# Output projection of a hybrid streaming layer: the 32 sample rows computed in four column tiles and routed first

## The diff under test

The sample rows leave the units. Their products are made in four calls of `sample_out`, each 16 plain float32 matmuls of 128 columns whose four 32-column weight tiles stand side by side (`LANES` = 4) and write 32 rows each of one PSUM bank, from `m_s` = `m_hi` + `m_lo` and the unsplit `raw` weights. The calls sit behind `pb[8]` and inside the first three units. VectorE adds the four groups to `x2`. Routing goes sample, tile 0, 1, 2, 3 (`ROUTED`); tile 3, 128 rows, is the last and is turned and put through the logits in halves. Half of unit 1 is computed within unit 0; the second low part of `w_out` moves from behind `pb[13]` to behind `pb[15]`; VectorE overwrites a `raw` buffer only after `sample_out` has read it. The high and low parts of expert 0's first weights (`early`) move from units 6 and 7 to units 2 and 3. `x_first` is split in pieces between the steps of the last routing.

```diff
-WO_ORDER = [(0, 0), (1, 0), (2, 0), (0, 1), (1, 1), (2, 1), (3, 0), (3, 1), (4, 0), (4, 1)]
+WO_ORDER = [(0, 0), (1, 0), (2, 0), (0, 1), (1, 1), (2, 1), (3, 0), (3, 1)]
+SAMPLE = NTILE - 1
+ROUTED = [SAMPLE, 0, 1, 2, 3]
...
-        h2_u = at("h2_u", AT_H + 15232, [P, KC // 2, NT])[0:TS, :, 0:2 * P]
+        h2_u = at("h2_u", AT_H + 15232, [P, KC // 2, NT])[:, :, 0:2 * P]
...
+        hook(pb[7], "m_sample", 0)
+        hook(pb[8], "srow", 0)
+        hook(pb[15], "m_sample", 1)
+        hook(pb[15], "wo_low", 1)
+        end = NTILE - 1
+        inside = {(wo[0], 3): [("srow", 1)], (wo[1], 5): [("srow", 2)], (wo[2], 1): [("srow", 3)],
+                  (wo[3], 2): [("turn", 0)], (wo[3], 6): [("logits", 0)], (wo[4], 2): [("rank", 0)],
+                  (wo[4], 3): [("turn", 1)], (wo[4], 6): [("logits", 1)], (wo[5], 2): [("rank", 1)],
...
+                  (wo[7], 3): [("turn", (end, 0))], (wo[7], 6): [("logits", (end, 0))]}
+        for what in (("x_first", (0, 0, 6)), ("turn", (end, 1)), ("x_first", (0, 6, 8)), ("x_first", (3, 0, 2)), ("logits", (end, 1)),
+                     ("x_first", (3, 2, 8)), ("idle", 8), ("rank", end), ("idle", 4), ("x_first", (end, 0, 8)), ("totals", 0)):
+            hook(wo[7], *what)
...
                 if seq == 4:
-                    sp.wait_ge(s_unit, wo[8] + 1)
-                    sp.wait_ge(s_xg[0], 16)
+                    sp.wait_ge(s_unit, wo[6] + 1)
                 elif seq == 8:
-                    sp.wait_ge(s_unit, wo[9] + 1)
+                    sp.wait_ge(s_unit, wo[7] + 1)
...
-            pool.wait_ge(s_unit, wo[7] + 1)
+            pool.wait_ge(s_unit, wo[4] + 1)
             pool.dma_start(xg_first, x_rows[0:CAP].rearrange("p (c n) -> p c n", c=KC // 2)).then_inc(s_xg[0], 16)
...
+            def sample_out(k):
+
+                pe.wait_ge(s_ms, 1 + k % 2)
+                pe.wait_ge(s_raw[WO_RAW[k]], 16)
+                for c in range(KC // 2):
+                    for g in range(LANES):
+                        last = pe.matmul(ps[TS * g:TS * g + TS, 3, P * (k // 2):P * (k // 2) + P], m_s[:, KC // 2 * (k % 2) + c],
+                                         raw[WO_RAW[k]][:, 512 * c + P * g:512 * c + P * g + P], start=k % 2 == 0 and c == 0, stop=k % 2 == 1 and c == KC // 2 - 1)
+                last.then_inc(s_srow, 1)
...
-                if u in (wo[0], wo[3]):
-                    pe.wait_ge(s_elo, 2 * b + 2)
+                if u == wo[0]:
+                    pe.wait_ge(s_elo, 1)
+                elif u == wo[3]:
+                    pe.wait_ge(s_elo, 4)
...
+                    steps = [(a, bank, c) for c in range(KC)]
+                    if u == wo[0]:
+                        emptied(pe, u - 2)
+                        steps[4:4] = [(1, bank_of[wo[1]], c) for c in range(4)]
+                    elif u == wo[1]:
+                        steps = steps[4:]
...
             def wo_apart(k):
 
                 dve.wait_ge(s_ehi, k + 1)
+                dve.wait_ge(s_srow, 2 + k + 1)
...
+                elif what == "sample_rows":
+                    dve.wait_ge(s_srow, 2 + LANES)
+                    for g in range(LANES):
+                        rows = x2[0:TS, SAMPLE].rearrange("t (h g n) -> t g h n", h=2, g=LANES)[:, g]
+                        last = dve.tensor_tensor(rows, ps[TS * g:TS * g + TS, 3, 0:2 * P].rearrange("t (h n) -> t h n", h=2), rows, ALU.add)
+                    last.then_inc(s_sadd, 1)
```

More of the change, by code:

```diff
@@ L174, in build @@
         h_s = lamt[:].rearrange("p a b -> p (a b)").rearrange("p (c t) -> p c t", t=TS)
+        m_s = h_s
         va = at("va", AT_KB, [P, NTILE, GH * DV])
@@ L358, in build @@
         s_sexp, s_spr = sem("s_sexp"), sem("s_spr")
-        s_spx, s_spT, s_hpv = sem("s_spx"), sem("s_spT"), sem("s_hpv")
+        s_spx, s_spT = sem("s_spx"), sem("s_spT")
+        s_hpv = s_srow = sem("s_hpv_srow")
         s_xres = sem("s_xres")
@@ L369, in build @@
         s_into = sem("s_into")
-        s_hu = sem("s_hu")
+        s_ms = s_sadd = s_hu = sem("s_ms_sadd_hu")
         s_sc = [sem("s_sc0"), sem("s_sc1")]
@@ L443, in build @@
         wo, pb = units_of["wo"], units_of["pb"]
-        whole = [wo[WO_ORDER.index((i, 1))] for i in range(NTILE)]
+        whole = {i: wo[WO_ORDER.index((i, 1))] for i in range(NTILE - 1)}
+        last_half = wo[6]
         for k, u in enumerate((pb[10], pb[13], wo[0], wo[1])):
             hook(u, "wo_apart", k)
[L447 to L467, removed]
+        hook(pb[7], "m_sample", 0)
+        hook(pb[8], "srow", 0)
+        hook(pb[15], "m_sample", 1)
@@ new lines, in build @@
+        hook(pb[15], "wo_low", 1)
+        x_bank = [bank_of[wo[5]], bank_of[wo[6]]]
+        end = NTILE - 1
+        inside = {(wo[0], 3): [("srow", 1)], (wo[1], 5): [("srow", 2)], (wo[2], 1): [("srow", 3)],
+                  (wo[3], 2): [("turn", 0)], (wo[3], 6): [("logits", 0)], (wo[4], 2): [("rank", 0)],
+                  (wo[4], 3): [("turn", 1)], (wo[4], 6): [("logits", 1)], (wo[5], 2): [("rank", 1)],
+                  (wo[5], 3): [("turn", 2)], (wo[5], 6): [("logits", 2)], (wo[6], 2): [("rank", 2)],
+                  (wo[6], 3): [("turn", 3)], (wo[6], 6): [("logits", 3)], (wo[7], 2): [("rank", 3)],
+                  (wo[7], 3): [("turn", (end, 0))], (wo[7], 6): [("logits", (end, 0))]}
@@ new lines, in build @@
+        for what in (("x_first", (0, 0, 6)), ("turn", (end, 1)), ("x_first", (0, 6, 8)), ("x_first", (3, 0, 2)), ("logits", (end, 1)),
+                     ("x_first", (3, 2, 8)), ("idle", 8), ("rank", end), ("idle", 4), ("x_first", (end, 0, 8)), ("totals", 0)):
+            hook(wo[7], *what)
+        act_hooks = {wo[2]: [("early", 0), ("sq", 0), ("turn", 0)], wo[3]: [("early", 1), ("sq", 1), ("turn", 1)], wo[4]: [("sq", 2), ("turn", 2)],
+                     wo[5]: [("sq", 3), ("turn", 3)], wo[6]: [("sq", (end, 0)), ("turn", (end, 0))],
+                     wo[7]: [("sq", (end, 1)), ("root", end), ("h2", end)]}
@@ L468, in build @@
+        dve_hooks = {wo[2]: [("sample_rows", 1), ("early", 0), ("h2", 0)],
+                     wo[3]: [("early", 1), ("route", 0), ("h2", 1), ("slots", 0), ("route", 1)],
+                     wo[4]: [("h2", 2), ("slots", 1), ("route", 2)], wo[5]: [("h2", 3), ("slots", 2), ("route", 3)],
+                     wo[6]: [("h2_u", 0), ("slots", 3)],
+                     wo[7]: [("turn", (end, 1)), ("h2_u", 1), ("root", end), ("route", end), ("slots", end)]}
         dve_first = {units_of["ra"][-1]: ("gla_in",), pa[5]: ("mixp",), pa[13]: ("snorm",)}
@@ L515, in key_bank, with rows_whole @@
             return 3 + k if k < 2 else 6 + k % 2
+        def rows_whole(eng, p, part):
+            if ROUTED[p] == SAMPLE:
+                eng.wait_ge(s_sadd, 3)
+            else:
+                emptied(eng, last_half if part == 0 else whole[ROUTED[p]])
         def emptied(eng, u):
@@ L767, in _, with rows_out @@
             pool.memset(lg[:], 0.0).then_inc(s_c2, 1)
-            def rows_out(i):
+            def rows_out(p):
+                i = ROUTED[p]
                 n = TILES[i][1]
-                pool.wait_ge(s_h2, i + 1)
-                pool.wait_ge(s_slot, i + 1)
+                pool.wait_ge(s_h2, p + 1)
+                pool.wait_ge(s_slot, p + 1)
                 for k in range(2):
-                    pool.indirect_dma_start(x_rows, bass.IndirectOffsetOnAxis(slot_i[0:n, k, i:i + 1], 0), h2[i % 2][0:n],
-                                            None).then_inc(s_sc[i % 2], 16)
+                    pool.indirect_dma_start(x_rows, bass.IndirectOffsetOnAxis(slot_i[0:n, k, i:i + 1], 0), h2[p % 2][0:n],
+                                            None).then_inc(s_sc[p % 2], 16)
             def block_in(e):
@@ L1006, in do @@
                     i, part = i if isinstance(i, tuple) else (i, None)
-                    n = TILES[i][1]
-                    emptied(act, wo[8] if part == 0 else whole[i])
+                    n = TILES[ROUTED[i]][1]
+                    rows_whole(act, i, part)
                     cols, acc = (slice(0, D), 40 + i) if part is None else (slice(512 * part, 512 * part + 512), 44 + 6 * part)
-                    step(act.activation(sq2[0:n, cols], x2[0:n, i, cols], ACT.Square, accum_out=stat[0:n, acc:acc + 1]))
+                    step(act.activation(sq2[0:n, cols], x2[0:n, ROUTED[i], cols], ACT.Square, accum_out=stat[0:n, acc:acc + 1]))
                     if part is None:
@@ L1028, in do @@
                 elif what == "h2":
-                    act.wait_ge(s_hu, 1)
+                    act.wait_ge(s_hu, 4)
                     act.wait_ge(s_sc[0], 64)
-                    act.activation(h2[0][0:TS].rearrange("p (c n) -> p c n", c=KC // 2), h2_u, ACT.Copy, scale=stat[0:TS, 49:50]).then_inc(s_h2, 1)
+                    act.activation(h2[0][:].rearrange("p (c n) -> p c n", c=KC // 2), h2_u, ACT.Copy, scale=stat[:, 49:50]).then_inc(s_h2, 1)
             def part_hi(part):
@@ L1319, in do @@
```

(108 more changed lines are left out.)

## The computation

```python
mix = jax.nn.sigmoid(ga) * u_a + jax.nn.sigmoid(gb) * u_b
x = x + mix @ p['w_out']                 # 1024 x 1024
x = x + hmoe(rms_norm(x, p['norm_ffn']), ...)   # top-1 of 4 groups, top-2 of its 4 experts
y = rms_norm(x, norm_final)
```

## The kernel as it stood

| | |
|---|---|
| time, median of 3 | 1036.52 us (1034.99 to 1037.8) |
| profiled execution: its own time / span | 1035.93 us / 1034.2 us |
| TensorE (PE) busy | 1006.6 us, 97% of the span |
| VectorE / ScalarE / GpSimd busy | 661.7 / 540.6 / 181.9 us |
| granted TensorE clock | 0.997 of full |
| 642 to 713 us (the projection): PE busy | 69.4 of 71 us |
| 738 to 780 us (experts): PE busy, DMA moved | 40.67 of 42 us, 412 GB/s |

### Its profile

The page is one execution under the profiler, slowest core; times in us unless marked ns, Lnnn a source line. Parts: engine busy times, 40 slices in busy tenths (PEclk is TensorE's granted clock), DMA queues, the critical chain, the costliest instruction groups (busy, mean ns, idle before and its releaser), DMA issues.

```text
span 1034.2 us, 17133 instructions
## 1 busy us (share of the span) xinstructions
PE 1006.6 (97%) x7036; PEld 895.5 (87%) x7036; DVE 661.7 (64%) x994; ACT 540.6 (52%) x719; POOL 181.9 (18%) x197
## 2 busy tenths in 40 slices
PE   9999999999999999999999999999999999999995
PEld 7999889998999888888988998878778888888884
DVE  5335842543223457767665666366898989889896
ACT  6237432522222345445475543233678878788874
POOL 1733000000000123332321020023111010010171
PEclk9999999999999999999999999999999999999998
DMA  8897546435446475475373280627999999999985
GB/s 200 226 224 165 72 68 96 79 39 102 82 42 142 87 125 64 78 71 61 102 224 124 62 270 21 244 82 258 415 411 414 412 414 414 413 415 412 416 184 140
DMA packets 118844, 203.47 MB, mean 197 GB/s; under 512 B 4749, under 2 KB 62125, under 8 KB 118770
## 3 DMA queue, kind: packets, MB, share of 16 engines
q1 hardware_dynamic: 103474, 149.04, 53.0%
q0 software_dynamic: 12656, 43.83, 12.9%
q10 hardware_dynamic: 2640, 9.57, 2.3%
HBM read 174.50 MB, written 27.93 MB: 196 GB/s over the span
## 4 chain that ended last, share of the span: by engine, by line
PE 82%; DVE 8%; ACT 5%; DMA 3%; issue 3%; POOL 0%; DVEq 0%; POOLq 0%; ACTq 0%; SPq 0%
PE ps L1265 22%; PE ps L1267 22%; PE ps L1266 21%; PE ps L1230 5%; PE ps L1425 2%; PE ps L1439 2%; DMA ring<-in_w_in_dram 1%; ACT w_hi L858 1%; PE ps L1401 1%; PE ps L1385 1%; PE ps L1333 1%; PE ps L1400 1%; PE ps L1540 1%; DMA xg<-x_rows 1%; DVE e_lo L1977 1%
## 5 line engine op out<-in xcount | busy, mean ns | idle before, releaser
L1977 DVE TENSOR_TENSOR e_lo<-raw,e_hi 128x2048 fp32r<-128x2048 f32 x96 | 219.1, 2287 | 27.2 <-ACT e_hi L1039 26.9
L1039 ACT ACTIVATE e_hi<-raw 128x2048 fp32r<-128x2048 f32 x96 | 184.0, 1918 | 54.0 <-PE ps L1267 43.4
L1265 PE MATMUL ps<-h_hi,w_hi 128*128 128x272 f32 x632 | 186.7, 295 | 0.0
L1267 PE MATMUL ps<-h_hi,w_lo 128*128 128x272 f32 x632 | 182.3, 288 | 0.0
L1266 PE MATMUL ps<-h_lo,w_hi 128*128 128x272 f32 x632 | 181.9, 288 | 0.0
L1765 DVE TENSOR_TENSOR w_lo<-ring,w_hi 128x2048 fp32r<-128x2048 f32 (+1 forms) x40 | 73.6, 1840 | 77.3 <-ACT w_hi L858 77.3
L858 ACT ACTIVATE w_hi<-ring 128x1024 fp32r<-128x1024 f32 (+1 forms) x56 | 79.6, 1422 | 78.3 <-PE ps L1267 72.6
L1265 PEld LDWEIGHTS ps<-h_hi,w_hi 128*128 128x128 f32 x632 | 119.1, 188 | 1.2 <-issue 0.7
L1266 PEld LDWEIGHTS ps<-h_lo,w_hi 128*128 128x128 f32 x632 | 119.1, 188 | 0.2
L1267 PEld LDWEIGHTS ps<-h_hi,w_lo 128*128 128x128 f32 x632 | 118.8, 188 | 0.0
L1265 PE MATMUL ps<-w_hi,h_hi 128*128 128x256 f32 x384 | 109.4, 285 | 0.0
(11 more groups left out here) (425 smaller groups left out, 2046.0 us busy)
## 6 DMA issues: line engine op xcount, KB each, us to landing
raw<-in_w_gate_dram SPq DMA_DIRECT2D x32, 1024.0 KB, 11.4
raw<-in_w_up_dram SPq DMA_DIRECT2D x32, 1024.0 KB, 10.0
raw<-in_w_down_dram SPq DMA_DIRECT2D x32, 1024.0 KB, 10.6
ring<-in_w_in_dram SPq DMA_DIRECT2D x24, 1024.0 KB, 10.3
x_rows<-zero POOLq DMA_DIRECT2D x16, 512.0 KB, 7.3
ring<-in_w_in_dram SPq DMA_DIRECT2D x16, 512.0 KB, 8.6
xg<-x_rows POOLq DMA_DIRECT2D x15, 512.0 KB, 6.2
y_rows<-yo ACTq DMA_DIRECT2D x14, 512.0 KB, 6.6
```

The source lines that it names most:

```text
L1039: act.activation(e_hi[buf][:], raw[slot][:], ACT.Copy).then_inc(s_ehi, 1)
L1265: pe.matmul(out, left[0], right[0], start=first, stop=False)
L1267: return pe.matmul(out, left[1], right[0], start=False, stop=final)
L1977: dve.tensor_tensor(e_lo[slot][:], raw[slot][:], e_hi[buf][:].bitcast(F32), ALU.subtract).then_inc(s_elo, 1)
```

## Forecast, written ahead of the run

TensorE was taken to bound the kernel at the projection. Products -11.3, sample calls +5, waits -1.9, longer tail +1 and scatter +3 gave -4.2 us, so 1032.3 us, range 1027.5 to 1037 us.

## On the chip

Change in run time: +0.64%.

The changed kernel took 1044.28 us (median of 8 runs, 1042.05 to 1050.6) against 1037.9 us for the kernel before (median of 8 too): a ratio of 1.0064, with a 95% interval of 1.0044 to 1.0083. It is slower by about 6.4 us, where 4.2 us less were forecast (1032.3 us). The profiled execution took 1045.32 us, its span is 1043.6 us, and the granted clock of TensorE over the span is 0.986, where it was 0.997. Of 47 runs of the kernel before that were timed beside the experiments, 30 took 1037.7 to 1040.6 us at a granted clock of 0.991 or 0.992 and 8 took 1034.6 to 1036.4 us at 0.997, so its profile, at 0.997, is one of its shortest runs, and the spans differ by 9.4 us where the medians differ by 6.4 us.

A forecast was written before the change was run, and what follows sets the result against it.

The forecast's parts named there:

- longer tail: Last routed tile, now 128 rows: twice the logits time and a longer copy, about 1 us before the first expert product.
- the projection should end 8 us earlier: End of the projection: 48 products removed, four sample calls added and waits saved were to bring it 8 us forward.
- The prices of the products: TensorE in the projection: about 0.235 us per removed product, 1.0 to 1.4 us per added sample call.
- the waits that were to go: TensorE in the projection: 0.9 us for the second low part, and 1 of 1.6 us for VectorE's sums.
- the forecast's own sum: Projection: -11.3 us for 48 products, about 5 us for four sample calls, -1.9 us for waits.
- 3 us, all of it wait: Last routed tile's scatter, four times the rows while weights fill the DMA: 3 us longer, all waited for by TensorE.
- So the shift stays: Behind the wait for expert 1's rows TensorE hardly waits, so the net gain of 4.2 us was to last.
- The side that the forecast named for a slower result: Scatter of 128 rows growing in proportion, some 19 us more at worst, near 1041 us; slower by over 0.3%: chance 0.11.

## Looking back

### Why the prediction was wrong

The forecast was 1032.3 us, from a projection that ends 8 us earlier, of which a longer tail and a longer scatter give 4 us back.

**The main cause of the 1044.28 us.** Two things took the gain back, each worth over 4 us: rows that wait behind weight loads, and routing that comes late on VectorE (the next paragraph). The first is the larger, as its 4.5 us, given below, are what is left beside a new wait of 3.0 us. The change lets the experts' weight loads go one unit before the projection's end without waiting for expert 0's first block. They then share the DMA with the scatter of the third tile and the load of that block: the scatter took 8.3 us to land instead of 2.6, the load 6.7 us instead of 4, and TensorE waited 8.3 us for the block, with a clock of 0.53 in the wait and, behind it, twelve records that took 2.93 us (1.60 us where idle work had kept the clock up). With the wait for the block put back the scatter landed in 2.75 us and the 8.3 us were gone. This alone did not make the kernel faster (1043.16 us), since the same weights then met the last tile's scatter and expert 1's rows, for which TensorE waited 3.9 us and fell to the lower clock. What costs is thus one thing in two places: rows that go through DRAM just when weights fill the DMA at 410 GB/s. Clearing both places took off 4.5 us: with the routing of the sample rows moved ahead the kernel took 1040.17 us, and with, besides, the wait for the block put back and later weights held until expert 1's rows had landed it took 1035.64 us, although TensorE then waited 3.0 us near the end, behind the last of the held weights. The Trainium skill, page "DMA: Bandwidth & Descriptors", section "Queues, rings and completion order", has each DMA engine take turns among the queues that have work for it, a packet at a time; the trace agrees as far as it goes, with the scatter at 2.75 us without the weights and 8.3 us beside them.

**The step that failed first: "the projection should end 8 us earlier".** Its last product started 1.6 us earlier. Counted from an earlier step that both kernels share (transposes of `scs` near 576 us), it is 1.9 us: 134.4 us to the last product against 136.3 us. The prices of the products held: a sample call took 1.08 us where 1.0 to 1.4 us were estimated, and the waits that were to go went. What the sum left out is where VectorE's work had moved. The second early low part, 2.28 us, stood ahead of the routing of the sample rows, TensorE waited 3.2 us for it ahead of their ranking, and then ran 6 us at a clock of 0.52. With the two steps swapped the kernel took 1040.17 us, 4.1 us less, and the same stretch took 129.5 us: 6.8 us less than before, of the 8 us forecast. Two waits that the sum did not have remain in it: 0.9 us for the operand of the first sample call and 1.1 us ahead of the ranking. With them, 4.3 us for the four calls and 1.3 us for the waits on VectorE's sums the forecast's own sum gives -11.3 + 4.3 - 0.9 - 1.3 + 0.9 + 1.1 = -7.2 us, near the 6.8 us measured. The four lanes ran side by side: sixteen matmuls of 128 columns took 1.08 us where eight of the same width through the whole array took 2.05 us (the first gather of `x_first` in the kernel before, at 712.96 us). The Trainium skill, page "TensorEngine Tiling (Array Packing)", section "Theoretical Speedup", gives up to four times where a dimension is 32 or less; 16 x 2.05 / 8 / 1.08 = 3.8 agrees.

**The step that was missed: the wait ahead of the block.** The diff showed that the weight loads no longer wait for the first block. The forecast did not price it, and had no wait for the block at all; it was 8.3 us.

**The step that came near in size but not in price: the scatter of 128 rows, "3 us, all of it wait".** It came near where the earlier waits were taken away: with VectorE's steps swapped and the wait for the block put back, TensorE waited 4.5 us for expert 1's rows, 3.5 us more than the kernel before. Part of this is luck: the scatter itself took only 1.8 us longer (7.6 against 5.8 us from the end of its issue), and the load of the rows, for which the forecast had no extra time, 1.6 us (8.35 against 6.79 us). The 1 us for the longer tail held, with 11.1 us from the projection's last product to expert 0's first against 10.2 us. But the wait brought a fall of the clock from 735 to 745 us. With idle work in that wait and nothing else changed, the time fell from 1038.56 to 1034.64 us: the fall cost 3.9 us, nearly as much as the wait. With it paid the kernel so edited is no faster than the kernel before (1.0006, 0.9991 to 1.0021); without it it is (0.9967, 0.9954 to 0.998). That its median lies 3.3 us below that of the kernel before, not far from the 4.2 us forecast, does not bear the forecast out: in the profiled executions expert 1's rows are transposed 1.7 us sooner and the span is 1.8 us shorter, so more than half of the shift of 5.1 us that expert 0's first product has (717.42 against 722.50 us) is lost in the wait for those rows. "So the shift stays" failed too.

The side that the forecast named for a slower result, a scatter that grows in proportion to its rows, is not what happened: the last tile's 128 rows took 4.5 us to land in the changed kernel and 4.8 to 7.6 us in the edited kernels, against 5.8 us for 32 rows before. The sum on that side was also loose: by the forecast's own terms a scatter longer by 3 + 4.2 = 7.2 us, under two fifths of its 19 us and not two thirds, would have taken the gain back.

What stays open: in the changed kernel the clock was at 0.50 again from 748 to 750 us, some 7 us behind a wait of 1.0 us for a low part, and no run isolates why. Most of the profiled executions, that of the changed kernel among them, also fell to the lower clock for some 3.4 us near 137 us, long ahead of the projection; that of the kernel before did not. The kernel before was profiled only at a clock of 0.997, so where it loses time when its clock is 0.991 is not shown, nor how much of a gain of 0.2 or 0.3% over its median is owed to that. Nor was it tried how long the later weights can be held: held until expert 1's rows had landed, they removed the wait (1035.64 us) but came 3.0 us late at the end.

### What to carry to other kernels

Work that is taken off a busy engine brings all that follows it forward, and each wait on that path has to be priced again: here the waits for ranks and for a block, which had slack before, took back what the shorter projection gave and 6 us more, and a wait for rows stood behind them. When a load's gate is moved, look at which small transfers on the path it will now share the DMA with. And price a new wait of TensorE with the clock behind it: look at the granted clock in the windows after it, and count the products there at their slower rate.

### What the runs showed that was not expected

A wait of 4.5 us cost another 3.9 us through the clock: the window of 8 us behind it held 28 records of TensorE, and 45 where idle transposes had filled the wait. Idle work in an earlier wait of 8.3 us did keep the clock up there, but the kernel was no faster (1047.13 us against 1044.28 us): in its trace the time saved ran into the next wait, 2.4 us, and the clock fell behind that one. The scatter of the same 128 rows landed 2.75 us after its issue with no weight load beside it and 8.3 us after it beside weight loads, three times as long.
